# Stick-breaking attention by chunks of 512 keys, with loops written out and the gate row and output reordered

## The diff under test

Units now go by chunks of 512 keys: the four query blocks of a group for one chunk, then for the next chunk to the left, and a scan takes its start value from the unit four back. Turns go by the same chunks, each seven units behind. The weights stand in four tiles of one chunk each, in place of one tile per group, and no longer lie over the tile of the softmax stage's low keys. The loops over pairs are written out in both attention stages. The constant rows of the softmax stage come by transfers of their own, not by ScalarE and VectorE. The first load of the stage takes the last 512 keys first. The gate row is summed in the token stage, with its bias as a second matmul; in the output stage the second block's loads are issued earlier, and the last block is worked and stored in halves.

```diff
 class Plan:
-    SHIFT = sum((NB - r) * P for r in range(QG)) + 4 * GW
+    LEAD = 7
     RING = 4
+    TILES = 4
...
+                for c in reversed(range(g + 1)):
+                    chunk = len(self.units) // QG
+                    for r in range(QG):
+                        a, z = c * GW, min((c + 1) * GW, (g * QG + r + 1) * P)
+                        self.units.append(dict(head=head, g=g, r=r, a=a, z=z, n=g - c, chunk=chunk))
+                    for j in range(c * QG, (c + 1) * QG):
+                        self.turns.append(dict(group=group, head=head, g=g, j=j, lowest=max(0, j - g * QG), chunk=chunk,
+                                               at=(j - c * QG) * P, starts=(j == c * QG),
+                                               first=(j == g * QG), last=(j == QG - 1)))
...
+        for x in range(T):
+            self.slots[(x + self.LEAD) % U].append((x, (x + self.LEAD) // U))
...
-    def pairs(eng, body):
-        body(0, True)
-        with eng.Fori(1, PAIRS) as it:
-            body(it, False)
+    def pairs(body):
+        for it in range(PAIRS):
+            body(it, it == 0)
...
-        for at in range(2):
-            sp.dma_start(buf["kk"][0][at * HD:(at + 1) * HD, :].bitcast(F32), qk[at, H * HD:H * HD + HD, :]
-                         ).then_inc(s_first, 16)
+        for cols, sem in ((late, s_first), (slice(0, late.start), s_keys)):
+            for at in range(2):
+                sp.dma_start(buf["kk"][0][at * HD:(at + 1) * HD, cols].bitcast(F32), qk[at, H * HD:H * HD + HD, cols]
+                             ).then_inc(sem, 16)
...
# the scan, on VectorE
-            if u["r"] == 0 and u["n"] == 0:
-                reached(dve, s_t, it * T + plan.turns_through(plan.rows[u["row"]]["group"] - GROUPS))
+            if u["r"] == 0:
+                reached(dve, s_t, it * T + (u["chunk"] - TILES + 1) * QG)
             if u["n"] > 0:
-                dve.wait_ge(s_scan, it * U + n)
+                dve.wait_ge(s_scan, it * U + n - QG + 1)
             nc.vector.tensor_tensor_scan(kept, keeps, beside[:, 0:b - a],
-                                         1.0 if u["n"] == 0 else w[u["g"]][:, u["r"], b:b + 1],
+                                         1.0 if u["n"] == 0 else w[(u["chunk"] - 1) % TILES][:, u["r"], 0:1],
                                          ALU.mult, ALU.bypass).then_inc(s_scan, 1)
...
# the turn, on TensorE
-            if tn["first"]:
-                pe.wait_ge(s_scan, it * U + plan.groups[tn["group"]]["units"])
+            if tn["starts"]:
+                pe.wait_ge(s_scan, it * U + (tn["chunk"] + 1) * QG)
...
# softmax stage
-        body(0)
-        with eng.Fori(1, PAIRS - 1) as it:
+        for it in range(PAIRS):
             body(it)
-        body(PAIRS - 1)
...
+    def load_rows(sp, hp, names):
+        for name, dst, value in (("kh", kh, ones), ("ql", ql, zeros), ("kl", kl, zeros)):
+            if name in names:
+                sp.dma_start(dst[hp][QK:KP, :].rearrange("p (n c) -> p n c", n=NB).bitcast(F32),
+                             value[QK:KP, :].unsqueeze(1).broadcast_to([1, NB, P])).then_inc(s_rows[hp], 16)
...
# token stage: the gate row
+            pe.wait_ge(s_ones, 1)
+            for j in range(2):
+                if j == 0:
+                    pe.wait_ge(s_bias, 32)
+                cols = slice(j * 512, (j + 1) * 512)
+                nc.tensor.matmul(pq[:, j, :], ones[:], keep[:, cols], start=True, stop=False)
+                mm = nc.tensor.matmul(pq[:, j, :], ones[0:1, :], bias[j], start=False, stop=True)
+            mm.then_inc(s_gsum, 1)
...
# output stage
-        dve.wait_ge(s_gate, 1)
-        dve.wait_ge(s_bgate, 16)
-        nc.vector.tensor_tensor(keep[:], po[1][:], bgate[:], ALU.add).then_inc(s_keep, 1)
...
+    def load_second(sp):
+        sp.wait_ge(*softmax.scored)
+        load_x(sp, 0)
+        load_mix(sp, 1)
+        load_x(sp, 1)
...
+            if n == NB - 1:
+                for j in range(2):
+                    for k in range(KD):
+                        mm = products(k, (j,))
+                    mm.then_inc(s_mm, 1)
+                break
```

More of the change, by code:

```diff
@@ L801, in tokens @@
         lat_of = pq[:].rearrange("p j n -> p (j n)")[:, 0:NW * P].rearrange("p (k n) -> p k n", k=NW)
+        bias = [dv[0:1, :], ln[0:1, 0:512]]
         s_ident = m.sem("ident")
+        s_ones = m.sem("ones")
+        s_bias = m.sem("bias")
+        s_gsum = m.sem("gate_sum")
+        s_gate = m.sem("gate")
         s_const = m.sem("const")
@@ L1298, in latents @@
                 pe.wait_ge(s_ln, 2 * m_ + 2)
+                if isinstance(m_, int) and m_ == 0:
+                    pe.wait_ge(s_gate, 1)
                 reached(pe, s_q1, m_)
@@ L1369 @@
 class Plan:
-    SHIFT = sum((NB - r) * P for r in range(QG)) + 4 * GW
+    LEAD = 7
     RING = 4
+    TILES = 4
     def __init__(self):
-        self.units, self.rows, self.turns, self.groups = [], [], [], []
+        self.units, self.turns, self.groups = [], [], []
         for head in range(2):
             for g in reversed(range(GROUPS)):
[L1386 to L1401, removed]
@@ new lines, in __init__ @@
+                group, first_turn = len(self.groups), len(self.turns)
+                for c in reversed(range(g + 1)):
[7 more added lines that the diff above has]
+                                               first=(j == g * QG), last=(j == QG - 1)))
@@ L1402, in __init__ @@
+                self.groups.append(dict(head=head, g=g, turn0=first_turn, turns=len(self.turns), units=len(self.units)))
         U, G, T = len(self.units), len(self.groups), len(self.turns)
-        self.U, self.G, self.T, self.R = U, G, T, len(self.rows)
+        assert U == T and U // QG % self.TILES == 0
+        self.U, self.G, self.T = U, G, T
         self.slots = [[] for _ in range(U)]
-        ends = []
-        for u in self.units:
-            ends.append((ends[-1] if ends else 0) + u["z"] - u["a"])
@@ L1559, in body @@
                 softmax.load_qk(sp, 0, 0, ("qh", "kh", "ql"))
+                softmax.load_rows(sp, 0, ("kh", "ql"))
             sp.wait_ge(s_pv, it * T + T // 2)
@@ L1565, in body @@
                 softmax.load_v(sp, 0, 0)
-                sp.wait_ge(s_z, PAIRS * U)
-                sp.wait_ge(s_t, it * T + plan.groups[GROUPS]["turns"])
                 softmax.load_qk(sp, 0, 0, ("kl",))
-                softmax.load_qk(sp, 0, 1, ("qh", "kh", "ql", "kl"))
+                for hp in range(2):
+                    softmax.load_rows(sp, hp, ("kl",))
             for g in (3, 2):
@@ L1573, in body @@
                 load_gate(it, g - 2)
+                if last and g == 3:
+                    sp.wait_ge(s_z, PAIRS * U)
+                    softmax.load_qk(sp, 0, 1, ("qh", "kh", "ql", "kl"))
+                    softmax.load_rows(sp, 1, ("kh", "ql"))
             if not last:
@@ L1578, in body @@
             store(it, 1)
[L1580 to L1583, removed]
+        for it in range(PAIRS):
+            body(it, it == 0, it == PAIRS - 1)
         store(PAIRS - 1, 0)
@@ L1614, in body @@
                 turn(it, x)
-        pairs(pool, body)
+        pairs(body)
     def scalar(act, softmax):
@@ L1675, in group_ends @@
                 for n, wraps in plan.due(x, after):
-                    if not (isinstance(it, int) and not 0 <= it - wraps < PAIRS):
+                    if 0 <= it - wraps < PAIRS:
                         body(it - wraps, n)
@@ L1687, in body @@
                 slot(it, turns_after(n, start))
-        pairs(act, body)
+        pairs(body)
         for i, turned in enumerate(plan.rest):
             slot(PAIRS, [turned])
-            softmax.rows_ahead(act, i)
         for x in range(AFTER + 5):
@@ L1731, in finish @@
             dve.wait_ge(s_half, it * G + n + 1)
-            if isinstance(it, int) and it == 0 and n == 0:
+            if it == 0 and n == 0:
                 dve.wait_ge(s_constr, 4)
@@ L1769, in body @@
                 slot(it, turns_after(n, start))
-        pairs(dve, body)
+        pairs(body)
         for i, turned in enumerate(plan.rest):
             slot(PAIRS, [turned])
-            softmax.maxima_ahead(dve, i)
+            softmax.maxima_ahead(dve, i, len(plan.rest))
         for x in range(AFTER + 5):
@@ L1787, in unit @@
             hp, i = u["head"], u["g"] * QG + u["r"]
-            if n == 0 and isinstance(it, int):
+            if n == 0 and it == 0:
                 pe.wait_ge(s_first, 96)
-            elif n in (0, plan.groups[0]["units"] if isinstance(it, int) else 0, U // 2):
+            elif n == QG and it == 0:
+                pe.wait_ge(s_keys, 32)
+            elif n in (0, plan.groups[0]["units"] if it == 0 else 0, U // 2):
                 pe.wait_ge(s_qk[hp], it * 96 + 96)
@@ L1828, in turn @@
                 tp = nc.tensor.transpose(pt[x % PTS][:, r * P:(r + 1) * P],
-                                         w[tn["g"]][:, r, tn["j"] * P:(tn["j"] + 1) * P], ident[:])
```

(81 more changed lines are left out.)

61 lines of the change are left out of this document (23 added, 38 removed).

## The program it belongs to

```python
h = rms_norm(x, norm_w) * (1 + scale) + shift          # shift, scale, gate = split(silu(c) @ w_ada + b_ada)
q_sb, k_sb, v_sb, g_sb, c_q, c_kv, k_rope, g_mla = split(h @ w_in)
# A: stick-breaking, 8 heads of 64, strictly causal
log_keep = where(strict, log_sigmoid(-z), 0)           # z = q k / 8
after = cumsum(log_keep, reverse over keys) - log_keep
o_sb = where(strict, exp(log_sigmoid(z) + after), 0) @ v * silu(g_sb)
# B: low-rank q and kv, rms norm of q and k heads, rotary part, causal softmax
o_mla = softmax(causal(q k / sqrt(96))) @ v * silu(g_mla)
return x + gate * (concat(o_sb, o_mla) @ w_out)
```

## Baseline

| | |
|---|---|
| time before, median of 3 (lowest to highest) | 2006.79 us (1998.55 to 2008.7) |
| profiled execution: its own time, its span | 2009.26 us, 2007.5 us |
| mean granted TensorE clock | 0.965 |
| busy: TensorE | 1862.4 us (93%) |
| busy: VectorE | 1251.5 us (62%) |
| busy: GpSimd | 1029.5 us (51%) |
| busy: ScalarE | 950.9 us (47%) |

### One profiled run, no edit

How to read it: one execution, slowest core, us unless ns; L and a number is a source line. 1 busy time by engine, 2 the same in 40 slices (tenths; PEclk the granted TensorE clock), 3 DMA queues, 4 the chain that set the end, 5 groups by cost and what they waited for, 6 DMA issues and landing times.

```text
span 2007.5 us, 31970 instructions
## 1 busy us (share of the span) xinstructions
PE 1862.4 (93%) x9757; PEld 1545.8 (77%) x9757; DVE 1251.5 (62%) x1875; ACT 950.9 (47%) x1892; POOL 1029.5 (51%) x1038
## 2 busy tenths in 40 slices
PE   7999999979999994799998989799999999987998
PEld 4888888859999993587777767588887887876786
DVE  4742222135555554799989899788988889872010
ACT  2521111133333332477776767577777777770000
POOL 3410000003333433299998989777877878771122
PEclk9999999989999996799999999899999999988999
DMA  7696522344555544631618053514550545315654
GB/s 274 225 315 201 170 89 89 116 179 158 182 180 191 185 160 138 159 85 50 161 38 194 22 148 68 128 46 86 108 123 23 126 94 103 118 43 163 188 183 147
DMA packets 224836, 273.83 MB, mean 136 GB/s; under 512 B 14000, under 2 KB 161744, under 8 KB 219328
## 3 DMA queue, kind: packets, MB, share of 16 engines
q1 hardware_dynamic: 221088, 266.58, 46.8%
q10 hardware_dynamic: 3616, 5.77, 1.0%
HBM read 159.06 MB, written 109.05 MB: 134 GB/s over the span
## 4 chain that ended last, share of the span: by engine, by line
PE 26%; issue 13%; POOL 9%; DVE 5%; DMA 3%; ACT 2%; SPq 1%; POOLq 0%; ACTq 0%; DVEq 0%
PE at_high L2287 8%; POOL sb_wh L1607 3%; PE at_low L2250 3%; DVE sb_w L1713 3%; PE at_b L2303 3%; PE at_low L1799 3%; POOL sb_wl L1609 2%; PE at_b L2304 2%; DMA out_x<-in_x 2%; POOL out_o L2422 2%; PE at_b L1828 2%; POOL wl L2083 1%; PE at_b L2315 1%; PE at_b L1843 1%; PE at_b L1844 1%
## 5 line engine op out<-in xcount | busy, mean ns | idle before, releaser
L2083 POOL TENSOR_TENSOR wl<-w,wh 128x512 fp32r<-128x512 f32 (+1 forms) x320 | 377.6, 1195 | 101.5 <-ACT wh L2110 95.6
L1609 POOL TENSOR_TENSOR sb_wl<-sb_wf,sb_wh 128x512 fp32r<-128x512 f32 (+2 forms) x240 | 286.4, 1193 | 19.2
L1713 DVE TENSOR_TENSOR_SCAN sb_w<-kp,sb_w,at_high 128x512 f32<-128x512 f32 x192 | 245.4, 1278 | 28.1 <-ACT kp L1635 12.6
L2109 ACT ACTIVATE w<-at_high 128x512 f32<-128x512 f32 (+1 forms) x320 | 170.8, 534 | 117.0 <-PE at_high L2287 58.5
L2162 DVE TENSOR_REDUCE nmx<-at_low 128x1 f32<-128x512 f32 (+2 forms) x320 | 191.6, 600 | 7.2 <-PE at_low L2250 4.3
L1635 ACT ACTIVATE kp<-at_low 128x512 f32<-128x512 f32 (+3 forms) x320 | 169.0, 531 | 32.7 <-PE at_low L1802 12.3
L1607 POOL CAST sb_wh<-sb_wf 128x512 fp32r<-128x512 f32 (+2 forms) x240 | 145.7, 607 | 57.3 <-ACT sb_wf L1646 56.8
L663 PE MATMUL pt_po<-h_hi,pt_wl 128*128 128x512 f32 x432 | 170.3, 394 | 0.0
L662 PE MATMUL pt_po<-h_lo,pt_wh 128*128 128x512 f32 x432 | 169.3, 392 | 0.0
L2110 ACT ACTIVATE wh<-at_high 128x512 fp32r<-128x512 f32 (+1 forms) x320 | 169.1, 529 | 0.0
L661 PE MATMUL pt_po<-h_hi,pt_wh 128*128 128x512 f32 x432 | 168.1, 389 | 0.0
(11 more groups left out here) (266 smaller groups left out, 4658.1 us busy)
## 6 DMA issues: line engine op xcount, KB each, us to landing
qk_mla<-tk_th SPq DMA_DIRECT2D x64, 192.0 KB, 2.1
qk_mla<-tk_tl SPq DMA_DIRECT2D x64, 192.0 KB, 2.4
whole<-in_w_ada SPq DMA_DIRECT2D x8, 1024.0 KB, 14.2
pt_w<-in_w_feat SPq DMA_DIRECT2D x16, 512.0 KB, 6.0
qk_sb<-pt_oh SPq DMA_DIRECT2D x32, 256.0 KB, 3.1
qk_sb<-pt_ol SPq DMA_DIRECT2D x32, 256.0 KB, 4.0
hT<-h_hi SPq DMA_DIRECT2D x16, 512.0 KB, 4.7
hT<-h_lo SPq DMA_DIRECT2D x16, 512.0 KB, 6.2
```

Of the source, the lines that this page charges most:

```text
L1609: nc.gpsimd.tensor_tensor(wl[i][:, lo:GW], wf[i][:, lo:GW], wh[i][:, lo:GW].bitcast(F32), ALU.subtract).then_inc(s_plo, 1)
L1713: nc.vector.tensor_tensor_scan(kept, keeps, beside[:, 0:b - a], 1.0 if u["n"] == 0 else w[u["g"]][:, u["r"], b:b + 1], ALU.mult, ALU.bypas ...
L2083: nc.gpsimd.tensor_tensor(wl[i][:, cols], w[i][:, cols], wh[i][:, cols].bitcast(F32), ALU.subtract).then_inc(s_lo, 1)
L2109: nc.scalar.activation(w[i][:, cols], zt[x % 2][:, cols], ACT.Exp).then_inc(s_w, 1)
```

## Measured

The edit saved 2.4% of the run time.

| | before | after |
|---|---|---|
| time, median (lowest to highest) | 2007.74 us (1998.55 to 2008.7, 4 runs) | 1958.07 us (1955.5 to 1960.68, 4 runs) |
| profiled execution: its own time, its span | 2009.26 us, 2007.5 us | 1960.68 us, 1958.9 us |

The ratio is 0.9764, with a 95% interval of 0.9742 to 0.9786: about 49 us less.

The account below looks back on a forecast made before the run. GpSimd was taken to bound the stick-breaking stage and TensorE the softmax stage. Terms: 13 + 3 + 8 + 3 + 12 - 3 = 36 us, plus about 6 us of clock; 2006.8 - 42 is about 1965 us, range 1940 to 1990.

Parts of the forecast that it names:

- What bounds the stage: Stick-breaking stage: GpSimd is tightest of three engines, 432.1 us in all, and the change gives it no less work.
- The start: Stick-breaking stage: GpSimd's first turn stands behind eight scans, not about twenty, the first four on narrow chunks; 12 to 14 us less.
- smaller first loads: Opening wait of 20.1 us for queries and keys: half as many bytes asked for first, about 3 us less.
- The gaps: Stick-breaking stage, looped pairs: GpSimd filled from 92% towards 95%, about 10 us, counted as 8 us less.
- The other side: Stick-breaking stage: TensorE waits for VectorE at every chunk, 160 us over 320 turns, about 2125 us; chance of slower 0.05.
- The softmax stage: Softmax stage, bound by TensorE: writing out its loops gives perhaps 3 us at the loop's turns.
- The output: Output stage: no 9.9 us wait for the gate row, last block in halves saves 2 us; 12 us less.
- token stage: Token stage: the gate matmuls move into it, which costs 3 us back.
- The clock: Two pauses: some of the clock lost in them returns, about 6 us more gained.

## Afterwards

### Why the prediction was right

The main cause of the measured outcome is the stick-breaking stage: its last GpSimd operation comes 32 us earlier, out of 48.6 us between the two profiled executions. Another 17.5 us are the output. Predicted were 42 us less, 1965 us in a range of 1940 to 1990; measured were 49 us less, 1958.07 us, a ratio of 0.9764 (0.9742 to 0.9786).

**What bounds the stage.** The prediction named GpSimd as the tightest engine, with work that the change does not lessen. That held: its two operations are busy for 429.2 us (432.1 before) of the 444.5 us from their first start to the last.

**The start.** It put 12 to 14 us on a first turn behind eight scans and not about twenty, and 3 us on smaller first loads. The way from first score to GpSimd's first operation fell from 25.7 to 8.7 us, 17.0 us. The mechanism was right and the price of a scan was too low: it counted 0.94 us, from five scans in 5 us that include pieces cut off by the stretch's edges, but in the kernel before the nineteen scans before GpSimd's first input take 23.3 us, 1.2 us each. With turns thirteen units behind and not seven the way was 13.9 us, 5.2 us for six units. The smaller loads gave about 2 us: TensorE's opening wait fell from 20.1 to 17.8 us, and it was 17.8 to 18.0 us in every trace with the split loads and 19.7 us in the other one without. No run changed the loads alone. Between the two profiled executions the first score came only 0.9 us earlier, since TensorE came to that wait 1.4 us later.

**The gaps.** It put 8 us on filling GpSimd's gaps in the looped pairs; 14.0 us were measured, a term that was sized too low. The stretch it was read from, 960 to 1060 us, holds no turn of GpSimd's loop. At its two turns GpSimd stood 4.0 us each, up to 1066 and 1182 us, so the term left out the largest gaps; with the old order written out they are gone. The experiments show that it is two effects that hang together. In microseconds from GpSimd's first to its last start in the stage:

| | in loops | written out |
|---|---|---|
| old order, about twenty units behind | 458.5 | 450.1 |
| new order, seven units behind | 465.2 | 444.5 |

The new order by itself makes this stretch 6.7 us longer as long as the loops stay. Written out, it makes it 5.6 us shorter. The loops cost 8.4 us in the old order and 20.7 us in the new one, and GpSimd's own gaps at its two turns of the loop are most of both: 8.0 us (4.0 and 4.0) and 17.8 us (9.5 and 8.3). With the loop of GpSimd alone put back in the changed kernel, it took 17 us more (ratio 0.9848, interval 0.9832 to 0.9865), and GpSimd stood 8.2 and 7.6 us at its two turns, with nothing that the trace shows it to wait for. So the turn of the loop is shown as the cause.

Why the gap is twice as long in the new order is open. One reason would be the transfers. With the loops put back in the new order, all of them or GpSimd's alone, the load of the next pair's queries and keys is issued 2.8 to 4.3 us before the gap, and each of the four gaps ends 11.1 to 12.5 us after that issue. In the old order it is issued 0.7 us before the gap, which ends 4.7 us after the issue. But the data queue was as full in the short gap (102.2% of the transfer engines) as in the longest (98.8%). The changed kernel has the same load in that place, and GpSimd is busy for 9.4 of 10 us there; so the load alone does not stop it. That a fetch of instructions queues behind the load would fit, but no run moved the load away from the turn, so it is not shown.

The Trainium skill's page "Runtime: NRT & Kernel Launch", section "Instruction fetch mechanics", says that a taken branch to a target outside the engine's current two pages of instructions has to fetch that page by DMA before the engine goes on. The trace agrees as far as it goes: in the 9.5 us gap two packets of instructions came in, and the trace names nothing else that GpSimd waited for; the page gives no time for it.

**The other side.** The strongest way to a slower kernel was that TensorE would wait for the scans at every chunk, half a microsecond for each of 320 turns. It waited for them 1.5 us in all. A lead of seven units was enough.

**The softmax stage.** It put 3 us on writing out its loops. The stage as a whole, from GpSimd's last stick-breaking operation to the last product, is 0.8 us longer: its entry, up to the first product of weights with values, grew from 12.3 to 16.6 us, which fits that twenty score pieces now have to be worked within seven turns (with thirteen it was 12.6 us), and the products behind it run 3.5 us shorter, 485.7 us. So this term failed: no gain was measured. Whether the loops gave the 3.5 us is not settled. In the kernel before, writing the loops out did shorten these products, from 489.2 to 485.7 us; but in the changed kernel they take 485.8 us with the loops put back, and up to 488.2 us in traces where nothing in this stage was changed.

**The output.** It put 12 us here, less 3 us in the token stage; measured were 17.5 us, and the token stage lost nothing to the gate row: TensorE came to the opening wait of the stick-breaking stage at 790.3 to 793.7 us in five traces with the row summed there, and at 792.2 to 793.6 us in three without. The wait of 8.2 us for the bias in the token stage stands where TensorE had waited 13.8 us before, for the first weights that VectorE splits. The prediction read the pause before the second block as a wait for the gate row alone, and that step was incomplete. The pause had two causes in a row: all of the second block's transfers waited for the last store of the softmax stage, and the gate row's bias came behind them. With the gate row back in the output stage and the early loads kept, TensorE waited 1.3 us for it, and the kernel took about 5 us more (ratio 0.9788, interval 0.9764 to 0.9812, not clear of the changed kernel's). With the loads late and the gate row kept in the token stage, it stood 7.6 us for the data, and the kernel took about 7 us more (ratio 0.9798, interval 0.9782 to 0.9814, which overlaps a little too). So the two parts are shown by the waits in the traces, and by the times only roughly. The end with the last block in halves gave 2.8 us, by the trace alone: from the last products of TensorE to the end of the span it is 5.3 us in place of 8.1.

**The clock.** A further 6 us that the prediction put on a higher clock were not found as a gain of their own, and no run shows that figure. At the start of the stick-breaking stage the granted clock did rise sooner: after the opening wait it was 0.50 to 0.57 from 825 to 840 us before (0.50 is the lower of its two levels, 1.2 GHz), and is 1.00 (2.4 GHz) from 820 to 840 us now; but before, VectorE's scans set the pace there (4.68 of every 5 us). In the output the loss only moved: before, the granted clock was 0.50 after the pause of 9.9 us (four products of the output took 2.05 us), and now it is 0.50 at the first products of the output, after TensorE was busy for only 2.58 of 5 us at the end of the softmax stage; four products take 2.05 us there as well, and 1.07 us later on.

The right total is thus in part luck. The three large terms (start, gaps, output) were where the gain is, though for the gaps and the output the reading behind them was incomplete, and they were sized too low by 15.5 us together (33 predicted, 48.5 measured). The small ones (first load, softmax stage, clock, token stage) added up to 9 us, of which 0.1 us shows between the two profiled executions. The two errors partly cancel.

### What to carry to other kernels

In a stage that is saturated on one engine, look for what that engine waits behind at the start, and where it stands without a reason in the trace. Here the shorter start and the missing gaps gave 31 of 49 us. A longer start is won back only in part: with turns thirteen units behind, 4.0 of 5.2 us came back where the stage drains into the next. Put straight code on the engine that sets the pace first: here its own turn of the loop was 15.8 us of the 17 us that its loop cost. When you read the gaps of a loop, take a stretch that holds the loop's turn. Before a transfer is made smaller, see what else is issued beside and behind it.

### What had not been expected

GpSimd's turn of a loop was not free here, and its price was not fixed: GpSimd stood 4.0 us at it in the kernel before, and 7.6 to 9.5 us with the new order. And asking for half as many bytes first shortened the wait for them by only 2.3 us of 20.1. The last two of the four small query loads took 8.6 us to land, 11.5 before. The rest of the loads were issued right behind, and all transfer engines were busy (a share of 1.03 from 805 to 815 us); that they held up the first loads fits this, but no run shows it.
